# Grouping the attention queries and the scan's output products by head instead of by half-array pairs

**Profiler page.** One profiled execution on the slowest core, in us unless ns is written; L12 is line 12 of the kernel. 1 busy time (PEld: TensorE's weight loads), 2 busy tenths in 40 slices (PEclk: granted clock), 3 DMA queues, 4 the chain that ended last, 5 costly groups with the idle time before them and its releaser, 6 DMA issues.

```text
span 1522.2 us, 18616 instructions
## 1 busy us (share of the span) xinstructions
PE 1452.5 (95%) x7530; PEld 1166.4 (77%) x7530; DVE 997.4 (66%) x1391; ACT 499.2 (33%) x675; POOL 488.4 (32%) x131
## 2 busy tenths in 40 slices
PE   7999987799899999999999999989989999999998
PEld 6678654486789787788888887768878888888886
DVE  4769888744942745677996975582347888884122
ACT  5443364453332433121222222322234333332211
POOL 0003212002533432334343433333432444443440
PEclk9999999899998999999999999999999999999998
DMA  6323000022332321232334232213232333332321
GB/s 184 111 68 98 1 2 1 2 85 74 101 104 83 111 83 56 64 103 83 111 83 111 84 110 83 83 62 105 83 111 56 95 99 94 101 95 92 97 76 56
DMA packets 165798, 125.60 MB, mean 83 GB/s; under 512 B 9195, under 2 KB 163602, under 8 KB 165714
## 3 DMA queue, kind: packets, MB, share of 16 engines
q1 hardware_dynamic: 163506, 122.19, 26.6%
q10 hardware_dynamic: 2208, 2.23, 0.5%
HBM read 122.31 MB, written 2.10 MB: 82 GB/s over the span
## 4 chain that ended last, share of the span: by engine, by line
PE 84%; DVE 12%; ACT 2%; issue 2%; DMA 0%; DVEq 0%; ACTq 0%
PE bank L418 24%; PE bank L420 24%; PE bank L419 24%; PE bank L370 1%; PE bank L965 1%; PE bank L981 1%; PE bank L400 1%; DVE prob L1945 1%; ACT w_hi L1217 1%; DVE m_blk L1967 1%; DVE tmp L1965 1%; DVE op_lo L1709 1%; DVE rs_gn L2100 1%; DVE conv_b L2325 1%; PE bank L698 1%
## 5 line engine op out<-in xcount | busy, mean ns | idle before, releaser
L1169 POOL TENSOR_TENSOR w_lo<-w_raw,w_hi 128x2048 fp32r<-128x2048 f32 (+1 forms) x102 | 467.6, 4584 | 835.1 <-ACT w_hi L1217 819.2
L418 PE MATMUL bank<-op_hi,w_hi 128*128 128x512 f32 x1384 | 552.2, 399 | 18.1 <-DVE op_lo L1688 6.3
L420 PE MATMUL bank<-op_hi,w_lo 128*128 128x512 f32 x1384 | 545.0, 394 | 0.0
L419 PE MATMUL bank<-op_lo,w_hi 128*128 128x512 f32 x1384 | 544.8, 394 | 0.0
L418 PEld LDWEIGHTS bank<-op_hi,w_hi 128*128 128x128 f32 x1384 | 263.4, 190 | 79.7 <-issue 13.8
L419 PEld LDWEIGHTS bank<-op_lo,w_hi 128*128 128x128 f32 x1384 | 263.6, 190 | 57.5 <-issue 2.0
L420 PEld LDWEIGHTS bank<-op_hi,w_lo 128*128 128x128 f32 x1384 | 262.9, 190 | 56.5
L1217 ACT ACTIVATE w_hi<-w_raw 128x2048 fp32r<-128x2048 f32 (+1 forms) x110 | 208.5, 1896 | 294.4 <-PE bank L420 290.4
L2217 DVE SCALAR_TENSOR_TENSOR bank<-pad_b,par,bank 128x512 f32<-128x512 f32 x232 | 175.3, 756 | 7.8
L2384 DVE TENSOR_TENSOR tmp<-tmp,conv_f 128x512 f32<-128x512 f32 x22 | 101.5, 4615 | 16.4 <-ACT tmp L1635 16.4
L2125 DVE TENSOR_TENSOR x_res<-bank,x_res 128x512 f32<-128x512 f32 x16 | 11.1, 691 | 103.0 <-PE bank L420 102.9
(11 more groups left out here) (378 smaller groups left out, 1738.1 us busy)
## 6 DMA issues: line engine op xcount, KB each, us to landing
w_raw<-in_w_in SPq DMA_DIRECT2D x30, 1024.0 KB, 5.1
w_raw<-in_w_up SPq DMA_DIRECT2D x44, 512.0 KB, 5.1
w_raw<-in_w_in SPq DMA_DIRECT2D x35, 512.0 KB, 5.1
w_raw<-in_w_kv SPq DMA_DIRECT2D x8, 1024.0 KB, 5.7
w_raw<-in_w_down SPq DMA_DIRECT2D x8, 1024.0 KB, 5.0
w_raw<-in_w_out SPq DMA_DIRECT2D x4, 1024.0 KB, 5.0
w_raw<-in_w_att_out SPq DMA_DIRECT2D x4, 1024.0 KB, 5.1
w_raw<-in_w_a_out SPq DMA_DIRECT2D x4, 1024.0 KB, 5.0
```

Of the source, the lines that this page charges most:

```text
L418: nc.tensor.matmul(b[:, 0:width], h, xh[:, x0 + k, 0:width], start=start and k == ks[0], stop=False)
L419: nc.tensor.matmul(b[:, 0:width], h, xl(x0 + k, width), start=False, stop=False)
L420: mm = nc.tensor.matmul(b[:, 0:width], l, xh[:, x0 + k, 0:width], start=False, stop=stop and k == ks[-1])
L1169: nc.gpsimd.tensor_tensor(w_lo[u % 2][:, 0:nk, :], w_raw[u % 2][:, 0:nk, :], w_hi[u % 2][:, 0:nk, :].bitcast(F32), ALU.subtract).then_inc( ...
```

**Timings so far.**

| | before |
|---|---|
| median of 3 runs | 1527.0 us (1523.95 to 1528.08) |
| profiled execution: time, span | 1523.95 us, 1522.2 us |
| busy in the span: PE, PEld | 1452.5 us (95%), 1166.4 us (77%) |
| busy in the span: DVE, ACT, POOL | 997.4 us (66%), 499.2 us (33%), 488.4 us (32%) |
| chain that ended last: PE, DVE, ACT | 84%, 12%, 2% |
| busy from 194 to 278 us: PE, DVE, ACT | 69.00, 75.00, 48.11 of 84.00 us |
| busy from 346 to 376 us: PE, DVE, ACT | 28.02, 11.37, 10.32 of 30.00 us |

**Reference program.**

```python
q_abs = jnp.einsum('bthd,hrd->bthr', q, w_uk) * (HEAD_DIM ** -0.5)      # 8 heads, d = 64, r = 128
...
s = jnp.einsum('bqhr,bqkr->bhqk', qa.astype(f32), c_sel)

def step(S, inp):                                                     # one token of the scan, 8 heads of 64 x 64
    r_t, w_t, k_t, v_t, kk_t, a_t = inp
    sa = jnp.einsum('bhij,bhj->bhi', S, -kk_t)
    S = (S * w_t[:, :, None, :]
         + sa[..., None] * (kk_t * a_t)[:, :, None, :]
         + v_t[..., None] * k_t[:, :, None, :])
    return S, jnp.einsum('bhij,bhj->bhi', S, r_t)
```

**Modification.** The absorbed queries: before, two heads' matmuls were issued one behind the other every second step of the loop over heads; now each step issues one, two heads ahead of its use. ScalarE's copies move with them. The scan's output: before, a portion held two of the four head pairs, even and odd heads in turn, in 128 partitions and 256 columns of a bank; now a portion holds the four even or the four odd heads, in 64 partitions and 512 columns. VectorE's additions follow that shape.

```diff
-            def absorbed_pair(first):
-                bs = [bank(("qa", h)) for h in (first, first + 1)]
-                for odd in range(2):
-                    rows = slice(HD * odd, HD * odd + HD)
-                    done(nc.tensor.matmul(bs[odd][:, :], wukT[rows, first // 2, :], qT[rows, first // 2, :], start=True, stop=True),
-                         ("qa", first + odd))
+            def absorbed_query(h):
+                rows = slice(HD * (h % 2), HD * (h % 2) + HD)
+                b = bank(("qa", h))
+                done(nc.tensor.matmul(b[:, :], wukT[rows, h // 2, :], qT[rows, h // 2, :], start=True, stop=True), ("qa", h))
...
-                absorbed_pair(0)
+                absorbed_query(0)
+                absorbed_query(1)
...
-                if h % 2 == 0 and h + 2 < NH:
-                    absorbed_pair(h + 2)
+                if h + 2 < NH:
+                    absorbed_query(h + 2)
...
-            def scan_out(c, half):
-                cs = chunk(c)
-                for odd in range(2):
-                    evacuated(pe, ("rb", c, odd))
-                b = bank(("yT", c, half))
-                for i in (2 * half, 2 * half + 1):
-                    at = slice(P * (i % 2), P * (i % 2) + P)
+            def scan_out(c, odd):
+                rows, cs = head_rows(odd), chunk(c)
+                evacuated(pe, ("rb", c, odd))
+                b = bank(("yT", c, odd))
+                for i in range(NI):
+                    h, o = NI * odd + i, b[rows, i * P:i * P + P]
                     if c:
-                        for odd in range(2):
-                            nc.tensor.matmul(b[head_rows(odd), at], state[c % 2][head_rows(odd), i, :], ar[head_rows(odd), i, 1, cs],
-                                             start=True, stop=False)
-                    for odd in range(2):
-                        mm = nc.tensor.matmul(b[head_rows(odd), at], us_t[c % 2][odd][:, i * HD:i * HD + HD],
-                                              g_b[:, c, NI * odd + i, :], start=c == 0, stop=True)
-                done(mm, ("yT", c, half))
+                        nc.tensor.matmul(o, state[c % 2][rows, i, :], ar[rows, i, 1, cs], start=True, stop=False)
+                    mm = nc.tensor.matmul(o, us_t[c % 2][odd][:, i * HD:i * HD + HD], g_b[:, c, h, :], start=c == 0, stop=True)
+                done(mm, ("yT", c, odd))
...
-                if h % 2 == 0 and h + 2 < NH:
+                if h + 2 < NH:
                     absorbed_query(h + 2)
-                    absorbed_query(h + 3)
...
-            def scan_out(c, half):
-                evacuated(dve, ("yv", c, half))
-                y, b = y_scan[:, 2 * half:2 * half + 2, c * P:c * P + P], take(dve, ("yT", c, half))
-                evac(V.tensor_tensor(y, b[:, 0:2 * P].rearrange("p (i t) -> p i t", i=2), y, ALU.add), ("yT", c, half))
+            def scan_out(c, odd):
+                rows = slice(HD * odd, HD * odd + HD)
+                for i2 in range(2):
+                    evacuated(dve, ("yv", c, i2))
+                y, b = y_scan[rows, :, c * P:c * P + P], take(dve, ("yT", c, odd))
+                evac(V.tensor_tensor(y, b[rows, :].rearrange("p (i t) -> p i t", i=NI), y, ALU.add), ("yT", c, odd))
```

**Outcome.** New time over old: 1.0089, so slower.

The kernel after takes 1540.7 us (median of 7 runs, 1533.5 to 1544.1) against 1527.0 us before: 13.7 us slower, ratio 1.0089 with a 95% interval of 1.0064 to 1.0113. Its profiled execution took 1539.81 us. TensorE's granted clock varies from execution to execution in all kernels of this study (mean over the span 0.963 to 0.976), and the times with it.

A forecast was written before the change was run, and what follows sets the result against it. Attention was taken to follow VectorE, the scan TensorE. Queries +0.3, three chunks with a state +9.0, chunk 0 +0.9 and the last addition +0.2 made +10.4 us, shaded to +8.5: 1535.5 us, range 1529 to 1539.

The forecast's parts named there:

- main mechanism: Scan: output matmuls lose their partners in the opposite half and change tile shape twice as often; +9.0 us, chunk 0 +0.9 us.
- the smaller cost that the prediction also weighed: Scan: shape change free between matmuls of one half; a chunk takes 3.7 us, +0.8, the sum near +3 us.
- The discount: Whole kernel: the summed +10.4 us shaded to +8.5 us for some overlap that survives.
- The sum: Attention and scan: all terms together, +10.4 us before shading.
- The queries: Attention: a lone query loses its partner's overlap, mostly into TensorE's idle time; +0.3 us allowed.
- The way to a kernel that is not slower: Halves hardly overlapped before, four instructions serial in 0.37 us; spread queries shorten attention: about 1526 us; same 0.14, faster 0.04.

**Why the prediction missed the time though its main mechanism held.**

**What sets the outcome.** The change made the kernel 13.7 us slower (1527.0 to 1540.7 us) because the scan's output matmuls no longer work in both halves of TensorE's array at once and change the tile shape twice as often. With the scan change alone and the clock at full speed the scan took 39.6 us instead of 30.0 us: +9.6 us, nearly all on TensorE, all on the path to the end. On top of this, TensorE's granted clock fell in both traces of the kernel after: in the first it was 0.51 for 13.8 us of the scan, which took 45.7 us instead of 39.6 us; in a second it fell twice and the scan took 51.6 us.

**The mechanism and its sizes were right.** The prediction read from the trace of the kernel before that four neighbouring instructions were two steps of 0.115 us side by side plus 0.14 us for the change of shape, and made 5.9 us of a chunk with a state (16 groups of 0.37 us) and 2.1 us of chunk 0. Measured: 16 x 0.361 = 5.8 us and 2 x 1.02 = 2.04 us. With the four state matmuls of a portion put first, still in one half, eight instructions took 1.01 to 1.02 us. With the 0.361 us for two, that gives 0.109 us per instruction and 0.143 us per change of shape. Had that change been free between matmuls of one half, the smaller cost that the prediction also weighed, the scan would have grown by about 3 us and not by 9.6 us. The Trainium skill, page "TensorEngine Tiling (Array Packing)", section "Tiling Modes", says that a change of the tiling mode drains TensorE and that different tiles can work in parallel. The traces agree, with the 0.143 us per change, and with four instructions before in the 0.37 us that two need now.

**The discount was wrong.** The sum was +10.4 us (10.1 us for the scan, 0.3 us for the queries), and it was shaded to +8.5 us "for some overlap that survives". None survived: at full clock the scan grew by 9.6 us. Its terms were 0.9 us in chunk 0, 8.5 us in the three others and 0.14 us at the end, against the predicted 0.9, 9.0 and 0.2 us. The sum was nearer than its discount. That the kernel with the scan change alone took 8.6 us more in one set of runs, close to the +8.5 us, is luck: in its trace the stretch behind the scan was 2.7 us shorter than before.

**The step that failed is the clock, which the prediction did not mention.** It priced every group from rows at a granted clock of 1.00, and so put the cost of a fall in the longer scan at nothing, without a reason. It forecast 1535.5 us with an upper end of 1539 us; the kernel took 1540.7 us, and 1543.7 us in a second set of runs. With the scan change alone, whose traced scans kept the full clock, it took 1533.3 and 1535.1 us, inside the range. In both traces of the kernel after, the clock fell in the scan, each time in the middle of output matmuls in one half, with TensorE busy throughout; and it fell for some 3 us more right behind the scan, where the matmuls of the group norm's means took 5.33 and 5.24 us instead of 3.67 us. In the first trace the falls cost 6.1 us in the scan and 1.7 us behind it, in the second 12.0 and 1.6 us. An average can be estimated from the spans and mean clocks of the runs, as span times the share of the clock not granted: 49.8 us (24 runs) and 50.6 us (6 runs) with the whole change, 45.7 us (25 runs) and 46.3 us (11 runs) before, so about 4 us more per execution.

What makes the clock fall there stays open. The clock stayed at 1.00 in the scan in all three traces with the old order and in the one with the state matmuls first, and also in both with the scan change alone, whose scan has the same instructions as that of the whole change. Mean clocks of 0.965 or less came in 2 of 10 runs with the scan change alone, in 11 of 30 with the whole change, and in none of the other kernels (66 runs); but no trace shows where the clock fell in those two runs. So the falls go with the new order of the scan as far as was seen. Why the whole change has them more often is not settled: the numbers of runs are small, and nothing was tried that moves only the position of the scan in time.

**The queries were rightly put at nearly nothing.** The prediction allowed them +0.3 us. With them alone changed the kernel took 1526.1 us, ratio 1.0009 (0.9994 to 1.0023), an interval that leaves room for up to 3.5 us; but the attention took 146.2 to 148.6 us in four traces with the queries in pairs and 146.4 to 148.3 us in four with one at a time. A lone query takes 1.05 us for its two instructions, the time that a pair needed for four, but VectorE leads that stage.

**The way to a kernel that is not slower fell.** It supposed that the halves hardly overlapped before, so that four instructions in 0.37 us were serial. In one half, two take 0.36 us.

**What to carry to other kernels.**

Where small matmuls use half of the array, put neighbours of the same tile shape in opposite halves, and let as many as possible of one shape follow each other; what that is worth is read from two rows with different counts between changes of shape. If the matmuls must stay in one half, grouping them by shape gives back half: here 34.5 us of scan instead of 39.6 us, 30.0 us with pairs. A rearranged stretch need not keep the clock it had, even with TensorE busy: here it lost it in two of the four traces with the change's order of the scan. Leave room for that in the range, and look at the granted clock by stage before a difference is put down to the instructions.

**What the runs showed of the hardware that was not expected.**

TensorE's granted clock fell to 0.50 to 0.51 for 12.9 to 13.8 us at a time while the profile shows TensorE busy without a gap (13.80 of 13.80 us). Each of these three falls began in the middle of output matmuls in one half of the array that changed the tile shape every two instructions. During a fall two instructions of scan_out took 0.62 us instead of 0.36 us, sixteen of scan_u 3.61 us instead of 1.93 us.
